# Differential attention: the closed accumulators are copied out of PSUM by ScalarE, three steps behind the tile's last exponential, where VectorE copied them

### Which function is being tuned?

```python
def diff_attention(q, k, v, lam_params, lambda_init, norm_g):
    ...
        s = jnp.einsum('bqhcd,bkhcd->bhcqk', qi, k).astype(jnp.float32) * (Dh ** -0.5)
        s = jnp.where(k_pos[None, :] <= t[:, None], s, NEG)
        p = jax.nn.softmax(s, axis=-1)
        a = p[:, :, 0] - lam * p[:, :, 1]
        return jnp.einsum('bhqk,bkhe->bqhe', a.astype(v.dtype), v)
    ...
    of = of * lax.rsqrt(jnp.mean(of * of, axis=-1, keepdims=True) + RMS_EPS) * norm_g
```

### What was edited?

The three copies of a tile go from VectorE's program to ScalarE's. ScalarE issues them in step n, behind the exponential of step n and behind that step's copy into YB or its tanh, where n-3 is the tile's last step; for the last tile they stand at the end of the stage. They wait for the tile's last product, and for VectorE to have read ac of the tile before. VectorE begins its work on ac when the third copy is done.

```diff
@@ def act_da
+        def keep(f, n):
+
+            act.wait_ge(*at("dpv", (s, n)))
+            if f:
+                act.wait_ge(*at("dsm", (s, f - 1, 4)))
+            for k in range(3):
+                w = 258 if k == 2 else 387
+                act.copy(out=ac[:, k, 0:w], in_=pb(4 + k)[:, 0:w]).then_inc(*tick("dfree", (s, f, k)))
+
         for n, st in enumerate(steps):
...
+            if n >= 3 and steps[n - 3]["last"]:
+                keep(steps[n - 3]["f"], n - 3)
+        keep(15, len(steps) - 1)
@@ def dve_da
         def close(f, n):
             i_ = f % 3
-            dve.wait_ge(*at("dpv", (s, n)))
-            for k in range(3):
-                w = 258 if k == 2 else 387
-                dve.tensor_copy(out=ac[:, k, 0:w], in_=pb(4 + k)[:, 0:w]).then_inc(*tick("dfree", (s, f, k)))
             dve.wait_ge(*at("dfree", (s, f, 2)))
```

More of the change, by code:

```diff
@@ L164 @@
     "ffp": "ffg ffu dn", "npa": "un_a gt xh sgm",
-    "daa": "dexp gth yb", "dap_p": "dmask dsa dsd gfix", "lnp": "lnr lng_p", "mga": "sg0 sg1", "woa": "hbf h1T lnsq lnx",
+    "daa": "dexp gth yb dfree", "dap_p": "dmask dsa dsd gfix", "lnp": "lnr lng_p", "mga": "sg0 sg1", "woa": "hbf h1T lnsq lnx",
     "npv": "un_v nrot hb x2 gT", "nav": "nsm cev wev sev nsel maskv ybf ya",
-    "dpa": "dun_a", "dpv": "dun_v drot", "dav": "dsm dfree dss dy", "mgv": "mt0 mt1 mtd", "lnv": "zt lnstat lnh z2 AT",
+    "dpa": "dun_a", "dpv": "dun_v drot", "dav": "dsm dss dy", "mgv": "mt0 mt1 mtd", "lnv": "zt lnstat lnh z2 AT",
     "xf0": "xf0 xz0", "xf1": "xf1 xz1", "xf2": "xf2 xz2", "w0": "wbuf0 dwbuf0", "w1": "wbuf1 dwbuf1",
```

### What did one profiled run look like?

How to read it: one execution, slowest core, us unless ns; L and a number is a source line. 1 busy time by engine, 2 the same in 40 slices (tenths; PEclk the granted TensorE clock), 3 DMA queues, 4 the chain that set the end, 5 groups by cost and what they waited for, 6 DMA issues and landing times.

```text
span 2750.1 us, 48514 instructions; the slowest of 8 cores (2727.2 to 2750.1 us)
## 1 busy us (share of the span) xinstructions
PE 2433.8 (88%) x16264; PEld 1247.4 (45%) x16544; DVE 1254.7 (46%) x2680; ACT 1184.4 (43%) x1498; POOL 790.9 (29%) x1427
## 2 busy tenths in 40 slices
PE   4978788898999899999979777898899988999998
PEld 2445445444444444444435444554444443444443
DVE  3755464244556412222685655533445663122237
ACT  2356667777514411011523566677773153100112
POOL 1133343333205500100641333423331063001018
PEclk9989999999999999999999898999999999999999
DMA  9520111510314442141564201206103225314202
GB/s 190 68 32 2 17 15 15 83 15 9 74 12 92 83 52 31 20 61 24 161 143 59 25 2 17 24 10 86 13 9 74 30 70 81 39 24 58 39 12 119
DMA packets 177470, 136.84 MB, mean 50 GB/s; under 512 B 89168, under 2 KB 162000, under 8 KB 176720
## 3 DMA queue, kind: packets, MB, share of 16 engines
q0 software_dynamic: 158736, 70.14, 21.9%
q1 hardware_dynamic: 18496, 63.59, 7.3%
HBM read 183.38 MB, written 16.78 MB: 73 GB/s over the span
## 4 chain that ended last, share of the span: by engine, by line
PE 72%; DVE 13%; issue 6%; ACT 5%; DMA 2%; POOL 1%; DVEq 1%; ACTq 0%; POOLq 0%; another core or an unknown queue 0%; SPq 0%
PE ps L1624 11%; PE ps L1593 11%; PE ps L1598 11%; PE ps L566 7%; PE ps L862 5%; PE ps L1189 4%; PE ps L930 4%; PE ps L1203 3%; PE ps L1509 3%; PE ps L1173 2%; ACT PT L958 2%; PE ps L882 2%; PE ps L1392 2%; PE ps L1384 2%; PE ps L922 1%
## 5 line engine op out<-in xcount | busy, mean ns | idle before, releaser
L958 ACT ACTIVATE PT<-ps 128x1024 bf16<-128x1024 f32 (+2 forms) x496 | 455.3, 935 | 237.0 <-PE ps L862 223.9
L1638 ACT ACTIVATE sgt<-ps 128x512 bf16<-128x512 f32 x176 | 105.2, 598 | 632.7 <-PE ps L1593 632.7
L1662 DVE TENSOR_TENSOR AT<-ps,sgt 128x512 bf16<-128x512 f32 x176 | 121.7, 692 | 510.6 <-PE ps L1598 480.1
L1593 PE MATMUL ps<-h1T,wgub 128*128 128x512 bf16 x1378 | 335.2, 384 | 13.8 <-DMA wgub<-wgu 11.7
L1598 PE MATMUL ps<-h1T,wgub 128*128 128x512 bf16 x1380 | 331.2, 380 | 1.5
L1252 ACT ACTIVATE DT<-ps 128x1024 bf16<-128x1024 f32 (+1 forms) x288 | 276.4, 979 | 100.5 <-PE ps L1173 99.2
L1624 PE MATMUL ps<-WDN,AT 128*128 128x512 bf16 x1377 | 304.7, 379 | 1.6
L989 POOL TENSOR_SCALAR_AFFINE_SELECT PT<-PT 128x128 bf16<-128x128 bf16 x512 | 144.1, 305 | 376.5 <-ACT PT L958 375.8
L930 PE MATMUL ps<-xT,dwbuf 128*128 128x512 bf16 x576 | 183.0, 395 | 78.0 <-DVE dRr L638 29.0
L1593 PEld LDWEIGHTS ps<-h1T,wgub 128*128 128x128 bf16 x1408 | 138.4, 99 | 179.6 <-issue 20.1
L1598 PEld LDWEIGHTS ps<-h1T,wgub 128*128 128x128 bf16 x1408 | 138.2, 98 | 167.8 <-issue 2.9
(11 more groups left out here) (194 smaller groups left out, 3401.7 us busy)
## 6 DMA issues: line engine op xcount, KB each, us to landing
wgub<-wgu POOLq DMA_DIRECT2D x44, 512.0 KB, 5.8
xf<-x SPq DMA_DIRECT2D x32, 512.0 KB, 5.0
z2acc<-x SPq DMA_DIRECT2D x32, 512.0 KB, 8.0
out<-z2acc SPq DMA_DIRECT2D x32, 512.0 KB, 2.7
WDN<-wdn POOLq DMA_DIRECT2D x44, 256.0 KB, 10.7
mwbuf<-wgm POOLq DMA_DIRECT2D x32, 256.0 KB, 4.7
wbuf<-wn POOLq DMA_DIRECT2D x20, 256.0 KB, 8.9
dwbuf<-wd POOLq DMA_DIRECT2D x20, 256.0 KB, 5.9
```

The lines of the kernel that those rows point to most:

```text
L958: act.activation(out=PT[n % NPT][:, 0:st["width"]], in_=ps[:, b:b + 2, :].rearrange("p a b -> p (a b)")[:, 0:st["width"]], func=AF.Exp, sc ...
L1593: mm = pe.matmul(pb(b), lhsT=wgub[j % 3][:, k, 0:128], rhs=h1T[:, k, cs], start=k == 0, stop=k == 7)
```

### How long did it take before?

| | |
|---|---|
| time, median of 3 runs | 2778.37 us (2749.23 to 3037.18) |
| time of the profiled execution | 2751.68 us |
| its span, slowest core | 2750.1 us (the cores: 2727.2 to 2750.1) |
| PE (TensorE matmul) busy | 2433.8 us, 88% of the span |
| DVE (VectorE) busy | 1254.7 us, 46% |
| ACT (ScalarE) busy | 1184.4 us, 43% |
| POOL (GpSimd) busy | 790.9 us, 29% |

### What was expected?

TensorE binds in steps with a gate piece, ScalarE in turn slots; 19 us of losses over eight heads, less some of 7 us of old waits, gave about +17 us on 2751.68: 2769 us, 8 times in 10 between 2748 and 2798.

### Faster or slower?

Run time went up by 0.58%.

The changed kernel takes 2768.52 us (median of 20 executions, 2764.6 to 3093.9) against 2752.74 us for the kernel before (20 executions, 2746.6 to 3084.9). The ratio is 1.0058 with a 95% interval of 1.0033 to 1.0084: slower by about 16 us, and within 2%. Some executions of either kernel had one die at a lower clock; the ratio leaves them out, and so do the times given for the experiments, which are medians of the others.

A forecast was written before the change was run, and what follows sets the result against it.

The forecast's parts named there:

- The sum: Whole kernel: 19 us lost over eight heads, some of 7 us of old waits against it, about +17 us.
- the turn slot's first step: Copies start near 590.2 us behind ScalarE's exponential and YB, next exponential moves from 590.07 to near 591.6: about 1.3 us lost.
- The turn slot's last step: Where a tile ends in the last step of a turn slot, an estimated loss of 0.6 us.
- The gate slots: Steps with a gate piece, where exponentials have slack: 0.25 us lost for each of two tiles of a head.
- VectorE's relief brings nothing else: Removing VectorE's copies saves only TensorE's 5.5 and 1.8 us of waiting, as VectorE was idle before them 90.5 us a stage.
- 19 us of forecast losses at the tiles: Turn and gate slots together: a head of four tiles loses 2.4 us, eight heads 19 us.

### Why was the prediction right or wrong?

The main cause of the measured +16 us: in eight of 32 tiles, those with Q = 1, the copies that free TensorE's banks stand in ScalarE's queue behind an exponential of 1.0 us and a copy of 0.69 us, in a part of the stage where ScalarE has no slack. With ScalarE copying these eight tiles alone the kernel took 2757.7 us against 2747.1 for before; with the other 24 alone it took 2746.8. With the same 32 copies, but the eight put ahead of the 0.69 us copy, the two stages lost 3.2 us and not 12.4. ScalarE works in order: the Trainium skill, PSUM — Partial Sum Buffer, section "Engine vs sequencer instructions", has the queues of ScalarE and VectorE as strictly first in, first out, and the trace agrees, with the copy of a bank that was ready at 588.72 us beginning at 589.84.

The late banks cost time twice: at the tiles' ends themselves, and by a lower clock in the steps around them. The table gives both differential stages together against the kernel before, in us (medians of the eight cores, so the columns don't add up exactly to the stages' growth). An end is the step with the first products of the next tile; the last column is the time at TensorE's lower level, 25 us in the kernel before.

| kernel | ends, Q = 0 | ends, Q = 1 | ends, Q = 2 | ends, Q = 3 | all other steps | at 1.2 GHz |
|---|---|---|---|---|---|---|
| changed, ScalarE copies all 32 tiles | -4.8 | +5.2 | +4.0 | +0.3 | +6.8 | 42 |
| the same, the eight with Q = 1 ahead of the copy into YB | -4.9 | -0.2 | +4.0 | +0.3 | +4.4 | 26 |
| ScalarE copies the eight tiles with Q = 1 | +0.4 | +5.0 | -0.3 | 0.0 | +4.4 | 36 |
| ScalarE copies the other 24 | -4.9 | 0.0 | +4.0 | +0.3 | +1.6 | 27 |
| VectorE copies, ScalarE does the same work and frees no bank | 0.0 | 0.0 | 0.0 | 0.0 | +7.3 | 34 |
| VectorE copies, but begins as late as ScalarE would or later | +2.5 | +7.4 | +7.4 | +2.9 | +8.1 | 44 |

- **The base of the forecast was wrong, and with it the direction.** The sum was about +17 us, and the runs gave +16. But the sum was set on the one profiled execution of before, 2751.68 us, and the predicted time, 2769 us, stood below the stated median of before, 2778.37 us of three runs of which one took 3037.18. Read against that median the forecast says 9 us faster, while its own sum says slower, and the kernel became slower. Twenty runs then put before at 2752.74. The step that failed is the one that didn't say that the median of three was itself off; the time and the difference can't both hold for a base of 2778.37.
- **The place of the largest loss, the turn slot's first step, was right; how it comes about was not.** The prediction had 1.3 us for each tile with Q = 1, 10.4 us for eight, as the delay of the next exponential (its own times, 590.07 and 591.6, give 1.5). The eight alone cost 10.2 us, but that they agree is luck. TensorE waited for the bank and not for the exponential, 1.43 us in place of 0.49 at one such end, and the ends lost 5.0 us in all, 0.6 us a tile. Most of the rest is the lower clock. The three copies took ScalarE 1.16 us where 1.4 were forecast. Where copies of the same widths free no bank, the exponential does cost TensorE 0.63 us; in the changed kernel the wait for the bank covers that.
- **The turn slot's last step was about right**: 0.6 us forecast, 0.5 measured at each of eight tiles.
- **The gate slots were wrong in sign.** The prediction had a loss of 0.25 us for each of two tiles of a head. Tiles with Q = 3 lost 0.05 us, and six tiles with Q = 0 gained about 0.8 us each, 4.8 us together.
- **"VectorE's relief brings nothing else" was wrong.** It was read from VectorE's idle time before the copies, 90.5 us in a stage. That is an average over all tiles: at tiles with Q = 0 VectorE was still at the tile before and began its copies 1.42 us late.
- **The clock was left out, and it is the largest missing term.** In the two stages TensorE spent about 42 us at 1.2 GHz where it had spent 25. Matmuls at the lower level run at half the speed, so 17 us more of it cost at most 8.5 us; the steps away from the ends in which the lower level appears took 7 us more than before, and those without it none. With the eight copies put ahead, the time at 1.2 GHz was back at 26 us.
- **5 to 8 us outside the stages were in no term of the sum.** That the total agrees with the forecast is chance: 19 us of forecast losses at the tiles against 12.4 in the stages, of which the tiles' ends make 4.7, and an excess elsewhere that stays open. The profiles of the five kernels made for the experiments differ there from before by -7.2 to +2.6 us, so it may not belong to the change at all; the interval of the ratio allows 9 to 23 us for the whole.

### What carries over to other kernels?

Before a copy that frees a buffer moves to another engine, look at what stands ahead of it in that engine's queue, tile by tile: its length matters less (475 ns against 510 here) than its place, and exchanging it with one 0.69 us instruction took back 9.2 of 12.4 us. An engine's mean idle time says nothing of the moment at which it is needed: VectorE was idle for 90 us of a stage and late at the short tiles, ScalarE was idle for 39 and late at others. Count what a wait does to the clock, too: in the changed kernel this made 7 us, more than the 4.7 us at the tiles' ends. And where the few runs of the kernel before scatter, say which of its times a forecast is relative to.

### What did the runs show of the hardware?

The wait that precedes a fall of TensorE's clock doesn't set it alone. At one place of the last head both kernels let TensorE wait about 2.25 us for VectorE before a transpose. In the kernel before (core 4, timeline) the eight products behind it take 0.62 us and the granted clock of the next stretch is 1.00:

```profile
692.02 0.38 PE L1217 MATMUL ps<-ident,ydb 128*128 128x128 bf16 x4 [2.26 <-DVE ydb L1347]
692.24 0.62 PE L1189 MATMUL ps<-VD,DT 128*128 128x129 bf16 x8
```
```profile
690.00:695.00 5.00, 2.92 (x34) 1.89 (x34) 2.14 (x3) 3.07 (x5) 3.87 (x7) 1.00 0.53 52
```

In the changed kernel (core 4) they take 1.07 us, and the granted clock is 0.72 there:

```profile
689.56 0.58 PE L1217 MATMUL ps<-ident,ydb 128*128 128x128 bf16 x4 [2.25 <-DVE ydb L1355]
689.94 1.07 PE L1189 MATMUL ps<-VD,DT 128*128 128x129 bf16 x8
```
```profile
690.00:695.00 5.00, 4.78 (x42) 2.83 (x39) 0.69 (x1) 3.54 (x5) 1.51 (x3) 0.72 0.56 52
```

The products of 129 columns follow each other at 57 ns in the one and 107 to 108 ns in the other. The Trainium skill, TensorE: Matmul & The Clock Gate, section "Wait — 56ns, not 53.3ns?", gives 55.6 and 106.7 ns for 128 columns at the two levels, and the trace agrees. The time at 1.2 GHz in both stages goes with what the tiles with Q = 1 cost TensorE: 25 us in the kernel before, 42 in the changed one, 36 with ScalarE copying the eight tiles with Q = 1 alone, 34 where only the exponentials behind them are late, and 26 and 27 where these eight are copied ahead of the copy into YB or by VectorE. A wait can thus cost more than its own length: with the eight put ahead, TensorE's waits for the copies fell by 5.3 us (10.1 to 4.8) and the stages by 9.2 us, though the exponentials behind them now cost it 3.3 us. Why the clock falls behind a wait in one kernel and not in the other is not shown.
